# An encoder block on eight cores: the other half's rows loaded as bf16, and the norm's gain multiplied into their projection weights

**Trace summary.** One profiled execution on the slowest core, in us unless ns is written; L12 is line 12 of the kernel. 1 busy time (PEld: TensorE's weight loads), 2 busy tenths in 40 slices (PEclk: granted clock), 3 DMA queues, 4 the chain that ended last, 5 costly groups with the idle time before them and its releaser, 6 DMA issues.

```text
span 3593.1 us, 64433 instructions; the slowest of 8 cores (3585.8 to 3593.1 us)
## 1 busy us (share of the span) xinstructions
PE 3520.3 (98%) x24020; PEld 2100.8 (58%) x24020; DVE 1433.3 (40%) x2467; ACT 1289.2 (36%) x2024; POOL 742.5 (21%) x766
## 2 busy tenths in 40 slices
PE   7989999999999999999999999999999999999997
PEld 3565555777777777755555554445555544555545
DVE  4693333322222222434544442224444322444436
ACT  4562222566666666622233331003333200233322
POOL 3363433300000001033222221002222100122244
PEclk9999999999999999999999999999999999999998
DMA  7453221000000002567622116971121388251157
GB/s 189 124 165 56 39 49 44 1 8 8 7 6 3 8 2 46 96 148 152 126 41 43 36 36 130 200 163 36 36 47 36 70 188 185 62 94 36 33 142 202
DMA packets 121330, 277.69 MB, mean 77 GB/s; under 512 B 13248, under 2 KB 51648, under 8 KB 115136
## 3 DMA queue, kind: packets, MB, share of 16 engines
q0 software_dynamic: 21312, 99.10, 16.4%
q1 hardware_dynamic: 79200, 138.81, 16.3%
q10 hardware_dynamic: 20512, 35.66, 3.3%
HBM read 303.39 MB, written 67.13 MB: 103 GB/s over the span
## 4 chain that ended last, share of the span: by engine, by line
PE 92%; DMA 2%; DVE 2%; ACT 1%; issue 1%; POOL 1%; DVEq 0%; ACTq 0%; SPq 0%; POOLq 0%
PE psall L1193 34%; PE psall L1205 12%; PE psall L631 9%; PE psall L852 7%; PE psall L835 6%; PE psall L837 6%; PE psall L1033 6%; PE psall L1216 4%; PE psall L394 2%; PE psall L803 2%; PE psall L810 2%; PE psall L796 1%; DMA xo<-xown 1%; ACT sqx L444 1%; POOL sa L562 1%
## 5 line engine op out<-in xcount | busy, mean ns | idle before, releaser
L1193 PE MATMUL psall<-AY,wup 128*128 128x412 bf16 (+1 forms) x5600 | 975.1, 337 | 0.0
L1193 PEld LDWEIGHTS psall<-AY,wup 128*128 128x128 bf16 x5600 | 546.8, 98 | 428.1 <-issue 0.4
L883 ACT ACTIVATE PT<-psall 128x768 bf16<-128x768 f32 (+1 forms) x768 | 567.0, 741 | 308.8 <-PE psall L837 296.6
L835 PE MATMUL psall<-QN,Kh 128*128 128x384 bf16 (+1 forms) x1536 | 459.2, 308 | 1.8 <-ACT PT L883 1.6
L837 PE MATMUL psall<-QR,KR 128*128 128x384 bf16 (+1 forms) x1536 | 459.0, 308 | 0.0
L1252 ACT ACTIVATE tg<-psall,ctab 128x410 f32<-128x410 f32 (+1 forms) x220 | 152.4, 693 | 820.8 <-PE psall L1193 811.1
L1205 PE MATMUL psall<-actT,wdn 128*128 128x512 bf16 x2048 | 442.4, 379 | 0.0
L1375 POOL TENSOR_TENSOR actT<-tg,tv 128x410 bf16<-128x410 f32 (+1 forms) x220 | 231.8, 1054 | 955.7 <-ACT tg L1239 939.5
L852 PE MATMUL psall<-Vh,PT 128*128 128x129 bf16 x4352 | 374.9, 220 | 0.1
L852 PEld LDWEIGHTS psall<-Vh,PT 128*128 128x128 bf16 x4352 | 306.4, 98 | 82.9 <-issue 0.2
L1205 PEld LDWEIGHTS psall<-actT,wdn 128*128 128x128 bf16 x2048 | 200.4, 98 | 241.5
(11 more groups left out here) (155 smaller groups left out, 3439.5 us busy)
## 6 DMA issues: line engine op xcount, KB each, us to landing
wup<-wup POOLq DMA_DIRECT2D x35, 1024.0 KB, 8.6
y1d<-rr ACTq DMA_DIRECT2D x128, 256.0 KB, 7.5
rr<-y1d SPq DMA_DIRECT2D x112, 256.0 KB, 6.5
xx<-xoth SPq DMA_DIRECT2D x32, 512.0 KB, 5.4
rr<-x1d SPq DMA_DIRECT2D x64, 256.0 KB, 7.0
wdn<-wdn POOLq DMA_DIRECT2D x32, 512.0 KB, 10.9
out<-x SPq DMA_DIRECT2D x48, 256.0 KB, 6.7
xo<-xown SPq DMA_DIRECT2D x12, 820.0 KB, 6.1
```

The source lines that it names most:

```text
L835: e.op.matmul(ps[a + u][:, 0:n], Kh[h % 2][:, 128 * kc:128 * kc + 128], QN[h % 2][:, c0:c0 + n], start=True, stop=False)
L883: e.op.activation(PT[i % 4][:, :, 0:n], psall[:, a:a + 2, 0:n], AF.Exp, scale=SCALE).then_inc(S("PT"), tick("PT", h, g, j))
L1193: t = e.op.matmul(ps[bk][:, 0:n + 2], w[:, u, k, :], AY[:, k, t0:t0 + n + 2], start=k == 0, stop=k == 15)
```

**Old kernel.**

- measured, three runs: 3593.08, 3787.46, 3884.42 us
- the profiled execution's own time: 3594.64 us
- its span, slowest core: 3593.1 us (3585.8 to 3593.1)
- busy share of the span: PE 98%, DVE 40%, ACT 36%, POOL 21%
- chain that ended last: PE 92%, DMA 2%, DVE 2%, ACT 1%, issue 1%, POOL 1%
- granted TensorE clock, core by core: 0.994 to 0.997
- own blocks / other blocks / convolution: to about 176 us / to about 273 us / matmuls steadily from 282 us
- ACT square of a 512x256 piece (L444): 1064 ns median
- POOL's issue of a casting weight load (L577): 543 ns mean
- DVE gain multiplication of 256 columns (L504): 342 ns median, 595 ns mean between 250 and 270 us

**Task.**

```python
D_MODEL = 2048; BATCH = 4; SEQ = 4096
IN_SPLITS = (512, 512, 64, 1024, 1024, 1024)   # q-latent, kv-latent, rope key, conv B, C, H
h = rmsnorm(x, attn_norm_g[l])                 # x * rsqrt(mean(x*x) + EPS) * g
z = h @ w_in[l]
c_q, c_kv, k_rope, gate_b, gate_c, sc_h = jnp.split(z, split_points, axis=-1)
q = (rmsnorm(c_q, q_a_norm_g[l]) @ w_q_b[l]).reshape(b, s, MLA_HEADS, QK_HEAD_DIM)
kv = (rmsnorm(c_kv, kv_a_norm_g[l]) @ w_kv_b[l]).reshape(b, s, MLA_HEADS, QK_NOPE_DIM + V_HEAD_DIM)
k_pe = apply_rope(k_rope[:, :, None, :], cos, sin)
attn = dense_bidirectional_attention(q, k, v)
y_conv = gate_b * conv3_centred(gate_c * sc_h, sc_conv_w[l])
x = x + concat(rmsnorm(attn), rmsnorm(y_conv)) @ w_o[l]
x = x + ConvFFN(rmsnorm(x))                    # up, conv3, SwiGLU, down; D_FF = 5632
return rmsnorm(x, final_norm_g)
```

**Patch.** The other half's rows are loaded by POOL's queue with a cast to bf16 straight into the tiles that TensorE reads (hX, now eight of them, two blocks), and the squares are taken of these. DVE's gain multiplication of them is gone. In its place the step `w5g` loads W5 once more, as f32 through one staging tile (stg) in four pieces, and DVE multiplies it by the gain into W5, after the last own block's use of it. The latents of all blocks are copied out of PSUM first, and squared two chunks at a time from the copy; a bank is free after the copy.

```diff
--- before.py
+++ after.py
@@ -123,12 +123,16 @@
         if own:
             steps += [("P", b, 1), ("P", b, 2), ("P", b, 3)]
             steps += [("ev", b, m) for m in range(4)]
+            if b == 4:
+                steps += [("w5g", 0), ("w5g", 1)]
             if nxt:
                 steps.append(("prep", b + 1, 0))
             steps += [("q", b, 0), ("ms", b), ("nkv", b), ("rope", b)]
             if nxt:
                 steps.append(("prep", b + 1, 1))
             steps += [("q", b, 1), ("swap", b), ("qev", b, 0)]
+            if b == 4:
+                steps += [("w5g", 2), ("w5g", 3)]
             if nxt:
                 steps.append(("prep", b + 1, 2))
             steps += [("q", b, 2), ("qev", b, 1), ("radd", b)]
@@ -289,11 +293,11 @@
     vst = at("vst", [128, 411], F32, AY0 + 28736)
     kps = at("kps", [128, 411], F32, AY0 + 30400)
     xo = row("xo", [[128, 4, 411]] * 4, F32, Y0, 6592)
-    xx = row("xx", [[128, 4, 256]] * 4, F32, Y0, 4096)
-    hX = row("hX", [[128, 4, 256]] * 4, BF16, Y0 + 16384, 2048)
-    Tk = [at("Tk0", [128, 411], F32, H0 + 66688), at("Tk1", [128, 411], F32, Y0 + 26368)]
-    sbs = at("sbs", [128, 4, 411], BF16, Y0 + 28032)
-    sbx = row("sbx", [[128, 4, 256]] * 2, BF16, Y0 + 28032, 2048)
+    hX = row("hX", [[128, 4, 256]] * 8, BF16, Y0, 2048)
+    stg = at("stg", [128, 5, 4, 128], F32, Y0 + 16384)
+    Tk = [at("Tk0", [128, 411], F32, H0 + 66688), at("Tk1", [128, 411], F32, Y0 + 26624)]
+    sbs = at("sbs", [128, 4, 411], BF16, Y0 + 28288)
+    sbx = row("sbx", [[128, 4, 256]] * 2, BF16, Y0 + 28288, 2048)
     R = at("R", [128, NE], F32, W0)
     zc = at("zc", [128, 4, 411], F32, W0 + 8224)
     msb = at("msb", [128, 411], F32, W0 + 14816)
@@ -346,7 +350,7 @@
         if key is None:
             return
         kind, ev = key[0], key[1:]
-        name = {"L": "sqz", "LR": "kp", "q": "sqz", "ms": "rln", "nkv": "v", "nq": "v", "C": "Cs", "H": "CH",
+        name = {"L": "zc", "LR": "kp", "q": "zc", "ms": "rln", "nkv": "v", "nq": "v", "C": "Cs", "H": "CH",
                 "B": "yb", "O": "x1", "G": "tap", "U": "tap", "dn": "dn", "nf": "rfl"}[kind]
         if kind in ("q", "nkv", "nq", "G", "U"):
             e.wait_ge(name, V(name, kind, *ev))
@@ -368,7 +372,8 @@
         if BLOCKS[b][0]:
             i = (4 * b + j) % 4
             return "xo%d" % i, xo[i]
-        return "xx%d" % j, xx[j]
+        i = 4 * (b % 2) + j
+        return "xx%d" % i, hX[i]
 
     def sums(b):
         return sbs if BLOCKS[b][0] else sbx[b % 2]
@@ -382,15 +387,20 @@
             if s[0] == "P":
                 b, j = s[1:]
                 own, c0, n = BLOCKS[b]
-                e.wait_ge("w5%d" % j, V("w5%d" % j))
-                e.wait_ge("hp", V("hp", b, j))
+                if own:
+                    e.wait_ge("w5%d" % j, V("w5%d" % j))
+                    e.wait_ge("hp", V("hp", b, j))
+                else:
+                    e.wait_ge("w5g", V("w5g", j))
+                    nm, xt = xslot(b, j)
+                    e.wait_ge(nm, V(nm, b, j))
                 for m in range(5):
                     if j == 0:
                         bk, before = A.take(("L", b, m) if m < 4 else ("LR", b))
                         freed(e, before)
                     bk = A.place[("L", b, m) if m < 4 else ("LR", b)]
                     for k in range(4):
-                        rhs = hT[:, 4 * j + k, c0:c0 + n] if own else hX[j][:, k, 0:n]
+                        rhs = hT[:, 4 * j + k, c0:c0 + n] if own else hX[4 * (b % 2) + j][:, k, 0:n]
                         t = e.op.matmul(ps[bk][:, 0:n], W5[:, j, m, k, :], rhs, start=j == 0 and k == 0,
                                         stop=j == 3 and k == 3)
                     if j == 3:
@@ -430,7 +440,10 @@
             n = BLOCKS[b][2]
             bk = A.place[key]
             e.op.copy(zc[:, m, 0:n], ps[bk][:, 0:n]).then_inc(S("zc"), tick("zc", *ev))
-            e.op.activation(sqz[:, m, 0:n], ps[bk][:, 0:n], AF.Square).then_inc(S("sqz"), tick("sqz", *ev))
+            if m % 2 == 1:
+                e.wait_ge("zc", V("zc", *ev))
+                e.op.activation(sqz[:, m - 1:m + 1, 0:n], zc[:, m - 1:m + 1, 0:n], AF.Square).then_inc(
+                    S("sqz"), tick("sqz", *ev))
 
         for s in ORDER_1:
             if s[0] == "prep":
@@ -493,16 +506,22 @@
             if s[0] == "prep":
                 b, j = s[1:]
                 own, c0, n = BLOCKS[b]
+                if not own:
+                    continue
                 nm, xt = xslot(b, j)
                 e.wait_ge(nm, V(nm, b, j))
-                if b == 5:
-                    e.wait_ge("sqx", V("sqx", 4, 3))
-                if b > 5:
-                    e.wait_ge("lat", V("lat", b - 1, "p", j) if j < 3 else V("lat", b - 1, 4))
                 for k in range(4):
-                    dst = hT[:, 4 * j + k, c0:c0 + n] if own else hX[j][:, k, 0:n]
-                    e.op.tensor_scalar(dst, xt[:, k, 0:n], ctab[:, C_GX + 4 * j + k:C_GX + 4 * j + k + 1], None,
+                    e.op.tensor_scalar(hT[:, 4 * j + k, c0:c0 + n], xt[:, k, 0:n],
+                                       ctab[:, C_GX + 4 * j + k:C_GX + 4 * j + k + 1], None,
                                        ALU.mult, ALU.bypass).then_inc(S("hp"), tick("hp", b, j))
+            elif s[0] == "w5g":
+                j = s[1]
+                e.wait_ge("stg", V("stg", j))
+                e.wait_ge("lat", V("lat", 4, "p", j) if j < 3 else V("lat", 4, 4))
+                for k in range(4):
+                    e.op.tensor_scalar(W5[:, j, :, k, :], stg[:, :, k, :],
+                                       ctab[:, C_GX + 4 * j + k:C_GX + 4 * j + k + 1], None,
+                                       ALU.mult, ALU.bypass).then_inc(S("w5g"), tick("w5g", j))
             elif s[0] in ("nkv", "nq"):
                 kind, b = s
                 n = BLOCKS[b][2]
@@ -547,6 +566,10 @@
                                               ALU.mult, ALU.mult).then_inc(S("ckvn"), tick("ckvn", b, m))
 
     def pool_1(e):
+        def rows(b, j):
+            nm, xt = xslot(b, j)
+            e.op.dma_start(out=xt[:, :, :], in_=xoth[b - 5, j]).then_inc(S(nm), tick(nm, b, j, by=16))
+
         for j in range(4):
             e.op.dma_start(out=W5[:, j, :, :, :], in_=w5_d[j]).then_inc(S("w5%d" % j), tick("w5%d" % j, by=16))
         for m in range(4):
@@ -568,6 +591,15 @@
                     e.wait_ge("nps", V("nps", "ms", b - 1))
                 e.op.tensor_tensor(sums(b)[:, j, 0:n], sa[:, 0, 0:n], sa[:, 1, 0:n], ALU.add).then_inc(
                     S("sb"), tick("sb", b, j))
+                if (b, j) == (4, 3):
+                    e.wait_ge("hp", V("hp", 4, 3))
+                    for bb in (5, 6):
+                        for jj in range(4):
+                            rows(bb, jj)
+                elif b > 5 and b + 1 < NB:
+                    e.wait_ge("sqx", V("sqx", b - 1, j))
+                    e.wait_ge("lat", V("lat", b - 1, "p", j) if j < 3 else V("lat", b - 1, 4))
+                    rows(b + 1, j)
             elif s[0] == "radd":
                 b = s[1]
                 n = BLOCKS[b][2]
@@ -601,22 +633,20 @@
         for s in ORDER_1:
             if s[0] == "prep":
                 i = PIECES.index(s[1:])
-                own_next = [i + 4] if i + 4 < 20 else []
-                if own_next:
+                if i + 4 < 20:
                     e.wait_ge("hp", V("hp", *PIECES[i]))
                     e.wait_ge("sqx", V("sqx", *PIECES[i]))
                     load(i + 4)
                 elif i == 19:
                     e.wait_ge("hp", V("hp", *PIECES[i]))
                     e.wait_ge("sqx", V("sqx", *PIECES[i]))
-                    for k in range(20, 24):
-                        load(k)
-                elif i >= 20 and i + 4 < len(PIECES):
-                    e.wait_ge("hp", V("hp", *PIECES[i]))
-                    e.wait_ge("sqx", V("sqx", *PIECES[i]))
-                    load(i + 4)
+                    e.op.dma_start(out=stg[:, :, :, :], in_=w5_d[0]).then_inc(S("stg"), tick("stg", 0, by=16))
                 if s[2] == 3 and s[1] > 0:
                     table(s[1])
+            elif s[0] == "w5g" and s[1] < 3:
+                j = s[1]
+                e.wait_ge("w5g", V("w5g", j))
+                e.op.dma_start(out=stg[:, :, :, :], in_=w5_d[j + 1]).then_inc(S("stg"), tick("stg", j + 1, by=16))
 
 
     def pe_C(e, A, N):
```

**Predicted.** With DVE relieved, ACT's squares alternating with POOL's sums were to set the period: 10 us less in steady blocks, 2 us more for staging, 2 us less in own blocks, 3593 - 10 = 3583 us; range 3568 to 3805.

**Effect.** New time over old: 1.0049, so close to no change.

| | before | changed |
|---|---|---|
| runs at the common clock | 3593.08, 3595.10 us | 3610.33, 3611.66, 3611.99, 3612.86 us |
| median of all runs | 3691.28 us (4 runs) | 3611.82 us (4 runs) |
| profiled span, slowest core | 3593.1 us | 3608.8 us |
| granted TensorE clock, core by core | 0.994 to 0.997 | 0.992 to 0.993 |

The ratio of the changed kernel to the kernel before is 1.0049, with a 95% interval of 1.0025 to 1.0073: slower, by 9 to 26 us.

The account below looks back on a forecast made before the run.

Parts of the forecast that it names:

- Step 1: Before the first other block: four W5 pieces through one staging tile, near 40 us from 152, costing about 2 us.
- The way to slower that the forecast itself named: Staging loads collide with eight queued row loads, 12 us each; first block some 20 us late; 3603 us.
- Step 2: Other half's steady blocks: without row scaling DVE falls to about 4.5 us; 1.5 us less over seven blocks, about 10 us.
- the right limit: Steady other blocks: ACT's row squares and POOL's sums alternate on one buffer, 2.56 us a round, unchanged.
- three terms: Taken off a steady block's 12.8 us: 1.0 us variance wait, 0.3 us freed banks, 0.2 us paired squares, leaving 11.3.
- The 1.0 us for ACT's wait on the variance: Steady block: about 1.0 us in which ACT waits for DVE's variance while DVE scales rows would go.
- The 0.5 us for banks and paired squares: Steady block: 0.3 us saved by banks freed by the copies and 0.2 us by squares in pairs.
- Step 3: Other half's blocks: four added POOL issues a block, 0.54 us each, bringing POOL to about 10 us.
- The own blocks: Evictions of the core's own blocks: some 2 us less.
- Nothing behind the first stage changed: Rest of the span: nothing behind 282 us changes.

**Why the prediction was wrong.**

The forecast was 3583 us, 0.3% faster; the kernel took 3611.82 us, 0.49% more than before (ratio 1.0025 to 1.0073). The range, 3568 to 3805 us, held that only because it was wide; the direction was wrong. The forecast was a sum: 10 us less for the steady blocks, since DVE no longer scales rows, 2 us less for the own blocks, and 2 us more for the reload of W5. The step that failed above all is the 2 us.

**The main cause.** The change reloads W5 through one staging tile, four pieces one after the other, each a load and a DVE multiplication, after the last own block's weights have been used and before the first other block can be finished. (Own blocks are those of the core's own half, other blocks the eight of the other half; a block's scale is the copy of its mean square out of PSUM, which starts when its matmuls are done.) That put 19 us into the stretch from the last own block's scale to the first other block's (45.13 us for 26.14). With the reload and the multiplications left out and all else of the change kept, that stretch took 23.99 us and the kernel 3590.89 us, 20.9 us less than 3611.82 and level with the kernel before (0.9991, 0.9979 to 1.0002); that kernel lacks the gain in the other half's projection.

**Step 1, the price of the staging: forecast 2 us, measured 19.** Two things were mis-sized.

- The chain. Forecast was about 40 us, from 152 to 190 or 192. It ran from 153.7 to 198.8 us, and so ended 7 to 9 us late: the loads took 8.6, 13.0, 6.4 and 5.8 us, against 7 to 8 forecast, and the multiplications 2.2, 2.2, 4.0 and 2.2. (The forecast's 1,311 KB a piece are 1,280 KB in the unit of the 820 KB load in 6.1 us from which it was estimated.) The 13.0 us load shared the DMA engines with eight row loads, and their mean busy share showed as 1.05, which is full, from 164 to 177 us. With four of those put off, it took 9.5 us but the next two took 7.7 and 8.3, and the time stayed at 3610.13 us (ratio 1.0044 to the kernel before).
- What stood behind it. The forecast took the end of the chain for the end of the block. It is the moment when the block's last quarter of matmuls may start, and in that kernel much besides came behind it: the last own block's q-latent norm stood behind the fourth multiplication in DVE's queue, ACT waited 9.61 us for it, and the next block's squares and the block's eviction stood behind that in ACT's. The scale came at 211.8 us, 13 us behind the last piece. With the multiplication of the second piece moved behind the last own block's rope and latents, it came 12.7 us behind the last piece, and with those of the last two pieces moved behind that norm as well, 7.7 us. The kernel took 3607.70 us and then 3606.76 and 3605.80: the gain was nearly eaten by a chain that ended 4.0 us later, mainly since DVE's queue now held the third multiplication up by 3.0 us. So some 5 us are the price of the order of the queues, and the rest is the chain and the block's own remainder.

The way to slower that the forecast itself named, loads that collide at 12 us each and 3603 us in all, was right in kind; only one load was that long, and the queue behind the chain did the rest.

**Step 2, the freed DVE time: forecast 10 us, measured nothing in the steady blocks.** DVE's load fell as told, from 12.5 to about 4.5 us a block, but a block took 12.6 us instead of 13.1, and not 11.3. And the 3 us over six blocks are not DVE's: they come with the new order of the evictions, in which each latent chunk is first copied out of PSUM and then squared in pairs from the copy. With these copies first alone, the rows still scaled and DVE busy 72.85 us of 76.52, six blocks took 76.52 us; with the rows cast and the scaling gone as well, without the reload, 76.53. As medians of the eight cores, in one trace each, this stretch took 78.66 us before, 75.75 with the copies first alone, 75.94 with the scaling gone as well and 75.89 in the changed kernel. The freed time shows only ahead of the first other block: from the last own block's scale to its scale it took 25.82 us with the scaling and 23.99 without, and the two kernels' times, 3591.19 and 3590.89 us, do not show even that.

The forecast had named the right limit, ACT's square and POOL's sum taking turns on one tile: from square to square it was 2.56 us before and after. It then gave this away by subtracting three terms from it. The 1.0 us for ACT's wait on the variance was 0.35 us: over six blocks ACT waited 1.13 us each time before and 0.78 us after. DVE's instruction for it now met POOL's sum of the last piece and took 0.99 us (224.07 to 225.06, the sum ending at 224.91) instead of the 0.29 us it takes undisturbed. The Trainium skill, in "SBUF — State Buffer", section "SBUF: two separate sides", describes the port pair that DVE and GpSimd share as an exclusive lock on which the loser fully blocks; those two end times agree with it. The 0.5 us for banks and paired squares did come, 0.3 us a block on the slowest core and 0.5 by the medians.

With the reload left out and a second tile for the squares, a block took 11.27 us and the kernel 3580.20 us (0.9965, 0.9952 to 0.9978). With the second tile alone in the kernel before, DVE busy 77.35 us of 80.58, a block took 13.4 us and the kernel 3594.78 and 3595.72 us, no less than before. So neither the freed DVE time nor the second tile shortened a block by itself. Whether the tile needs the freed DVE time, as DVE's load suggests, or only the copies first is not shown: no run had both with the scaling kept.

**Step 3, POOL's added issues: right.** They cost 0.57 us each, four a block, and POOL was busy 9.6 us of 13.0, about 10 forecast. The Trainium skill, in "DMA: Bandwidth & Descriptors", section "SWDGE vs HWDGE vs iDMA", ties a cast during a DMA to GpSimd, so these issues could not have stayed on SyncE; the trace has all of them on POOL.

**The rest.** The own blocks were forecast 2 us shorter. They ended 3.3 us later (the scale at 166.63 for 163.34). In three kernels with the copies first and no reload that scale came at 162.95 to 164.11 us, so the 2 us are not there. About 1.1 us of the delay go with the reload: the last own block took 29.66 us, and 28.53 or 28.54 in those three (on the slowest core of each). ACT's first square of the other half's rows stands ahead of that scale in its queue, and it waited 2.40 us for its row load. The remainder arose before this block, where six other kernels with the same own blocks were 1.4 to 2.6 us earlier; that is spread of the start. Nothing behind the first stage changed, as forecast: 3311.0 and 3309.7 us.

**What to carry to other kernels.**

When work is moved out of a steady loop into a one-time step before it, price that step as a serial chain in its own place: each link is a load, a computation and a handoff, it starts only when the old tile is free, and everything that stands behind it in the in-order queues waits too. Here 16 instructions a block were exchanged for 45 us of chain, and the loop gained nothing by it; the 3 us that it did gain came with the copies first.

Before a busy engine is relieved, read which alternation runs beside it at nearly the same height; lift both or neither. Give each part of a change a run of its own: it costs little, and here it told that the loop's gain belonged to the evictions and not to the part that was meant to bring it.

**What the runs showed of the hardware.**

- A casting load is no lighter for the DMA engines than the f32 load of the same source: in the steady blocks their busy share was 0.56 at 171 GB/s before, 0.62 at 177 GB/s with the copies first alone, and 0.62 at 97 GB/s after.
- One DVE instruction of 640 columns took 0.60 us by itself and up to 1.28 us beside POOL's sums; the third piece's four took 3.98 us instead of 2.19.
- TensorE's granted clock was 0.51 between 177 and 190 us, in and after a wait of 7.56 us that had begun at 174.9, and 0.57 from 207 to 212 us, behind a wait of 5.58 us. There the 16 matmuls that the first other block's scale waited for took 3.57 us, where 16 of the same shape took 2.25 us before at the full clock. So an estimate of the clock's part of the 19 us, from these rows, is about 1 us.
